# Third unit of split FFN weights in the down weights' buffers, the next FFN's second split halved into the tail, unread products between FFNs left out

### What does this kernel compute?

```python
def swiglu(h, w_gu, w_down):
    gate, up = jnp.split(h @ w_gu, 2, axis=-1)
    return (jax.nn.silu(gate) * up) @ w_down
...
x = x + 0.5 * swiglu(rmsnorm(x, ffn1_norm[i]), ffn1_w_gu[i], ffn1_w_down[i])
```

### What was edited?

Unit 2 of every FFN's up weights is split into the buffers of the down weights (`gu_buffers`), which are free at the start of an FFN once the FFN before it has ended; it no longer waits for unit 0's buffer. In return the first down units are split in block 1, after unit 2 has been read: units 0 to 3 all there, where before block 0 split units 0 and 1. In the last block, the upper split of the next FFN's second unit stands ahead of the split of the activations, and its lower split is made in two halves around the last activation and down splits, and no longer within the addition to x. `spin(6)` (12 matmul records, one 128x128 float32 product being two) is left out ahead of FFNs 2, 4 and 6, which follow on another FFN.

```diff
--- before.py
+++ after.py
@@ -373,8 +373,6 @@
     def scale_next(dve, at, q):
 
         then = next_step(at)
-        if q == 1 and is_ffn(at) and is_ffn(then):
-            gu_lower_dve(dve, at, NFT + 1)
         if then["kind"] == "final":
             return
         if then["kind"] == "ffn" and then["n"] in (CTX_FFN, CTX_FFN + 1):
@@ -605,6 +603,17 @@
     def sides(ap):
         return ap.rearrange("p (s r) -> p s r", s=2)
 
+    THIRD = 2
+
+    def gu_buffers(f):
+
+        if f % NFT == THIRD:
+            return down_all(down_hi), down_all(down_lo)
+        return gu_hi[:, f % GU_SLOTS, :], gu_lo[:, f % GU_SLOTS, :]
+
+    def down_all(w):
+        return w[:, 0:GU // D, :].rearrange("p a d -> p (a d)")
+
     def unit_freed(f):
 
         b, half = divmod(f, 2)
@@ -624,20 +633,27 @@
         if j % 2 == 0:
             act.wait_ge(load_done[g % RING], count(48 * (g // RING + 1), it, 48))
         if f >= GU_SLOTS:
-            act.wait_ge(up_done, count(unit_freed(f - GU_SLOTS), it, 4 * RING))
-        nc.scalar.activation(sides(gu_hi[:, f % GU_SLOTS, :]), gu_raw(g, j), ACT.Copy).then_inc(gu_upper, 1)
+            if f % NFT != THIRD:
+                act.wait_ge(up_done, count(unit_freed(f - GU_SLOTS), it, 4 * RING))
+            elif at["ffn"]:
+                act.wait_ge(down_done, NFT * at["ffn"])
+        nc.scalar.activation(sides(gu_buffers(f)[0]), gu_raw(g, j), ACT.Copy).then_inc(gu_upper, 1)
 
     def down_upper_act(act, at, j, it=None):
         g, f = at["load"] + j // 2, NFT * at["ffn"] + j
-        if f >= UPB:
+        if j < UPB:
+            act.wait_ge(up_done, unit_freed(NFT * at["ffn"] + THIRD))
+        else:
             act.wait_ge(down_done, count(f - UPB + 1, it, 2 * RING))
         nc.scalar.activation(down_hi[:, f % UPB, :], down_raw(g, j), ACT.Copy).then_inc(down_upper, 1)
 
-    def gu_lower_dve(dve, at, j, it=None):
+    def gu_lower_dve(dve, at, j, it=None, sides_=slice(0, 2)):
         g, f = at["load"] + j // 2, NFT * at["ffn"] + j
+        upper, lower = (sides(w)[:, sides_, :] for w in gu_buffers(f))
         dve.wait_ge(gu_upper, count(f + 1, it, 2 * RING))
-        nc.vector.tensor_tensor(sides(gu_lo[:, f % GU_SLOTS, :]), gu_raw(g, j), sides(gu_hi[:, f % GU_SLOTS, :]),
-                                ALU.subtract).then_inc(gu_lower, 1)
+        ins = nc.vector.tensor_tensor(lower, gu_raw(g, j)[:, sides_, :], upper, ALU.subtract)
+        if sides_.stop == 2:
+            ins.then_inc(gu_lower, 1)
 
     def down_lower_dve(dve, at, j, it=None):
         g, f = at["load"] + j // 2, NFT * at["ffn"] + j
@@ -694,7 +710,7 @@
                 pe.wait_ge(h_split, NQ * at["ffn"] + 2 * t + half + 1)
             elif half == 0:
                 pe.wait_ge(a_parts, count(f0 + 2 * (b - 1) + t + 1, it, 2 * RING))
-            w_u, w_l = columns(gu_hi[:, f % GU_SLOTS, :]), columns(gu_lo[:, f % GU_SLOTS, :])
+            w_u, w_l = (columns(w) for w in gu_buffers(f))
             dst = ps[:, UP_BANK + t, :]
             for n in range(KD // 2):
                 k = half * (KD // 2) + n
@@ -754,8 +770,10 @@
             else:
                 pe.wait_ge(ctx_ready, 3)
                 spin(24, 2)
+        elif last_step(at) in MIXERS and at["n"] < 8:
+            spin(6)
         elif at["n"] < 8:
-            spin(6)
+            pass
         else:
             pe.wait_ge(x_ready, NQ * (at["update"] - 1) + 3)
             spin(12, 2)
@@ -862,21 +880,23 @@
         def block(b, it=None):
             if b:
                 a_upper_of(b - 1, it)
-            down_upper_act(act, at, 2 * b, it)
+                down_upper_act(act, at, 2 * b - 2 if b == 1 else 2 * b, it)
             if 2 * b + 2 < end:
                 gu_upper_act(act, at, 2 * b + 2, it)
+            if b == 1:
+                down_upper_act(act, at, 1, it)
             silu_of(b, 0, it)
             silu_of(b, 1, it)
             if b == 0 and at["n"] >= 8:
                 gate_act(act, at)
+            if 2 * b + 3 < end:
+                gu_upper_act(act, at, 2 * b + 3, it)
             if b == NCH - 1:
                 a_upper_of(b, it)
+            if b == 1:
+                down_upper_act(act, at, 2, it)
+            if b:
                 down_upper_act(act, at, 2 * b + 1, it)
-                if 2 * b + 3 < end:
-                    gu_upper_act(act, at, 2 * b + 3, it)
-                return
-            gu_upper_act(act, at, 2 * b + 3, it)
-            down_upper_act(act, at, 2 * b + 1, it)
 
         for b in range(PEEL):
             block(b)
@@ -928,19 +948,28 @@
             u = 2 * ((b - PEEL) % RING)
             if b:
                 a_lower_of(b - 1, it)
-            down_lower_dve(dve, at, 2 * b, it)
+                down_lower_dve(dve, at, 2 * b - 2 if b == 1 else 2 * b, it)
             if sums is not None:
                 mod_tile_dve(dve, at, u, sums)
             if 2 * b + 2 < end:
                 gu_lower_dve(dve, at, 2 * b + 2, it)
+            if b == 1:
+                down_lower_dve(dve, at, 1, it)
             product(b, 0, it)
             product(b, 1, it)
             if b == NCH - 1:
+                if 2 * b + 3 < end:
+                    gu_lower_dve(dve, at, 2 * b + 3, it, slice(0, 1))
                 a_lower_of(b, it)
                 down_lower_dve(dve, at, 2 * b + 1, it)
+                if 2 * b + 3 < end:
+                    gu_lower_dve(dve, at, 2 * b + 3, it, slice(1, 2))
                 return
             gu_lower_dve(dve, at, 2 * b + 3, it)
-            down_lower_dve(dve, at, 2 * b + 1, it)
+            if b == 1:
+                down_lower_dve(dve, at, 2, it)
+            if b:
+                down_lower_dve(dve, at, 2 * b + 1, it)
             if sums is not None:
                 mod_tile_dve(dve, at, u + 1, sums)
```

### What does the profiler show before the change?

One profiled execution on the slowest core, in us unless ns is written; L12 is line 12 of the kernel. 1 busy time (PEld: TensorE's weight loads), 2 busy tenths in 40 slices (PEclk: granted clock), 3 DMA queues, 4 the chain that ended last, 5 costly groups with the idle time before them and its releaser, 6 DMA issues.

```text
span 3850.1 us, 46107 instructions
## 1 busy us (share of the span) xinstructions
PE 3735.1 (97%) x18052; PEld 3058.6 (79%) x18052; DVE 2156.8 (56%) x2916; ACT 1391.0 (36%) x1903; POOL 258.1 (7%) x322
## 2 busy tenths in 40 slices
PE   7999999999999999999998999999999999999999
PEld 6888878888687875888888788888888588888687
DVE  5745477671476755676745577555424555541254
ACT  3423244441444434444322244444311444431143
POOL 0001200000000001000003200000000100000000
PEclk9999999999999999999998999999999999999999
DMA  8742077663476643666632276454521355463443
GB/s 284 236 146 94 1 257 240 224 223 132 153 249 205 235 162 133 239 234 226 212 109 83 80 239 223 168 193 164 184 84 50 115 187 174 165 209 112 164 164 109
DMA packets 453524, 660.43 MB, mean 172 GB/s; under 512 B 15288, under 2 KB 385299, under 8 KB 452904
## 3 DMA queue, kind: packets, MB, share of 16 engines
q1 hardware_dynamic: 432280, 579.48, 44.4%
q0 software_dynamic: 21072, 78.56, 6.3%
HBM read 656.94 MB, written 2.00 MB: 171 GB/s over the span
## 4 chain that ended last, share of the span: by engine, by line
PE 93%; DVE 3%; ACT 2%; issue 1%; SPq 0%; POOL 0%; DMA 0%; POOLq 0%; ACTq 0%; DVEq 0%
PE ps L702 13%; PE ps L704 13%; PE ps L703 13%; PE ps L722 7%; PE ps L724 6%; PE ps L723 6%; PE ps L1208 4%; PE ps L1036 4%; PE ps L2892 3%; PE ps L712 2%; PE ps L1244 2%; PE ps L1412 1%; PE ps L1773 1%; PE ps L2612 1%; PE ps L2615 1%; PE ps L2889 1%
## 5 line engine op out<-in xcount | busy, mean ns | idle before, releaser
L639 DVE TENSOR_TENSOR parts<-ring,parts 128x2048 fp32r<-128x2048 f32 x286 | 654.6, 2291 | 558.1 <-ACT parts L628 558.1
L702 PE MATMUL ps<-parts 128*128 128x512 f32 x2288 | 909.8, 398 | 28.4 <-DVE silu L921 27.2
L704 PE MATMUL ps<-parts 128*128 128x512 f32 x2288 | 894.8, 391 | 0.0
L703 PE MATMUL ps<-parts 128*128 128x512 f32 x2288 | 894.2, 391 | 0.0
L628 ACT ACTIVATE parts<-ring 128x2048 fp32r<-128x2048 f32 x286 | 546.3, 1912 | 548.7 <-PE ps L704 510.5
L702 PEld LDWEIGHTS ps<-parts 128*128 128x128 f32 x2288 | 431.7, 189 | 119.5 <-DVE parts L639 33.2
L704 PEld LDWEIGHTS ps<-parts 128*128 128x128 f32 x2288 | 431.4, 189 | 92.3
L703 PEld LDWEIGHTS ps<-parts 128*128 128x128 f32 x2288 | 432.1, 189 | 85.1
L722 PE MATMUL ps<-parts 128*128 128x512 f32 x1144 | 450.3, 394 | 0.2
L724 PE MATMUL ps<-parts 128*128 128x512 f32 x1144 | 446.2, 390 | 0.0
L723 PE MATMUL ps<-parts 128*128 128x512 f32 x1144 | 445.3, 389 | 0.0
(11 more groups left out here) (430 smaller groups left out, 3995.5 us busy)
## 6 DMA issues: line engine op xcount, KB each, us to landing
ring<-in_ffn_w_gu SPq DMA_DIRECT2D x176, 1024.0 KB
ring<-in_ffn_w_in SPq DMA_DIRECT2D x110, 1024.0 KB
ring<-in_ffn_w_down SPq DMA_DIRECT2D x88, 1024.0 KB
ring<-in_ffn_w_out SPq DMA_DIRECT2D x55, 1024.0 KB
ring<-in_gdn_w_in SPq DMA_DIRECT2D x32, 1024.0 KB
arena<-in_w_mod POOLq DMA_DIRECT2D x24, 1024.0 KB, 5.8
xn<-in_w_mod POOLq DMA_DIRECT2D x24, 1024.0 KB, 7.3
arena<-in_w_mod POOLq DMA_DIRECT2D x48, 512.0 KB, 8.7
```

Of the source, the lines that this page charges most:

```text
L639: nc.vector.tensor_tensor(sides(gu_lo[:, f % GU_SLOTS, :]), gu_raw(g, j), sides(gu_hi[:, f % GU_SLOTS, :]), ALU.subtract).then_inc(gu_lowe ...
L702: nc.tensor.matmul(dst, h_u, w_u[:, :, n, :], start=(k == 0), stop=False)
L703: nc.tensor.matmul(dst, h_u, w_l[:, :, n, :], start=False, stop=False)
L704: ins = nc.tensor.matmul(dst, h_l, w_u[:, :, n, :], start=False, stop=(k == KD - 1))
```

### How long did it take before?

| | |
|---|---|
| time, median of 3 | 3852.8 us (3849.97 to 3853.48) |
| profiled execution | 3851.78 us, span 3850.1 us |
| PE busy | 3735.1 us (97%) |
| DVE busy | 2156.8 us (56%) |
| ACT busy | 1391.0 us (36%) |
| granted TensorE clock | 0.99 |
| chain that ended last | PE 93%; DVE 3%; ACT 2% |
| L639 (lower split of up units) | 286 times, mean 2291 ns |
| L628 (upper split of up units) | 286 times, mean 1912 ns |
| L645, L634 (the same of down units) | 286 times each, mean 1221 and 1057 ns |
| DMA | 660.43 MB, mean 172 GB/s |

### Did it help?

Run time went down by 1.1%.

The kernel after took 3809.14 us (median of 4 runs, 3806.54 to 3810.37) beside 3852.17 us for the kernel before: a ratio of 0.9888, 95% interval 0.9871 to 0.9905, or 43.0 us less. The same kernel, timed a second time, took 3802.66 us beside 3853.88 (0.9867, 0.9852 to 0.9882), 51.2 us less. Forecast were 3823 us, with a range of 3815 to 3837.

What follows compares the result with a forecast made beforehand. TensorE was taken to bound the kernel, with a hole in every FFN. 3852.8 - 27 (hole) - 4.4 (unread products) = 3821 us, taken as 3823 for tight splits; range 3815 to 3837.

Steps and rivals of the forecast that it cites:

- The main cause: First product of an up-projection quarter in every FFN: TensorE's wait, 13 times at most 2.1 us, should close, 27 us.
- The halved split: End of an FFN, residual sum: the norm holds the chain, so nothing counted for moving it, perhaps 0.2 us lost per border.
- The unread products: Three borders between FFNs: 12 products take 1.45 us of TensorE each time; leaving them out saves 4.4 us.
- tight splits: Should give back a little, above all where gated FFNs load ScalarE more: 3823 us taken instead of 3821.
- unit 3: FFN up weights: VectorE split ends at 707.75, wanted by TensorE at 709.2, so it still fits by some 1.4 us.
- the second down split: Moved into block 1 behind unit 2's release: counted ready about 1 us before TensorE asks for it.
- a late load of the fourth chunk: Ring slot given back later in every FFN: if the load came 7.5 us late, 3919 us; held unlikely, DMA queues idle.

### Why was the prediction wrong?

**The main cause was seen rightly and priced too low.** In the kernel before TensorE waited 2.1 us in every one of the 13 FFNs (the hole) because the third unit of split weights had to wait for the first unit's buffer. With the third unit in the down weights' buffers that wait is gone everywhere (27.2 us of waits to none), and this is what moved the time: with that part alone the kernel took 3816.92 us against 3853.10, 36.2 us less of the 43 that the whole change gave (51 in a second timing). The forecast took its idle time, 13 x 2.1 = 27 us, for the price. The 13 FFNs, each from its first up product to its last down product, became 38.8 us shorter. The step that failed is "the hole should close: 13 x 2.1 = 27 us": two things belong to it that are not in the line of the waits.

- *The restart.* The first product behind the hole cost 0.47 us on the chain for the usual 0.23. So the eight FFNs in which the clock stayed full each gained 2.30 to 2.40 us, not 2.1: about 3 us in all 13.
- *The clock.* In five of the 13 FFNs the granted clock stood at 0.5 (1.2 GHz for 2.4) for 3.4 us, from between 0.1 us before and 1.4 us after TensorE resumed from the hole, which cost 1.6 to 1.7 us each, 8.1 us. With the old hole filled by unread products, so that nothing else about the order changed, all five were gone and the kernel took 3846.54 us against 3853.10. The page's mean clock, 0.99 before and after, gives no sign of them. The Trainium skill, TensorE: Matmul & The Clock Gate, Terms, puts the penalty of a lowered clock at about the throttled time x (1 - K/N), K/N being the granted share: an estimate of 3.4 x 0.5 = 1.7 us. The traces agree, with 1.60 to 1.67 us.

**The halved split was priced at nothing, and that was wrong.** The change also moves the split of the next FFN's second unit out of the addition to x at the end of an FFN. The forecast held that the norm, not this split, kept the border between two FFNs, and feared 0.2 us lost. With the halved split alone the kernel took 3848.64 us against 3853.10, 4.5 us less, and the borders were 6.7 us shorter by the trace, of which 1.6 us is a halved stretch before FFN 11 that was also missing in a kernel with this split unmoved. The norm did hold the border, but it was itself late because of the split: GpSimd's first operation on the row sums took 1.51 us beside VectorE's 2.28 us split, and 0.30 us where no split ran beside it. The 1.5 us stood in the chain of the kernel before, on an operation of 128 numbers, and went into the forecast as the norm's own price. The Trainium skill, SBUF — State Buffer, SBUF: two separate sides, says that a VectorE operation with two SBUF inputs and a GpSimd operation that reads SBUF take a shared port pair exclusively, and that the later one waits for the whole of the earlier. The trace agrees: the GpSimd operation began 0.9 us after the split had begun and ended 0.2 us after the split's end.

**The unread products** were priced at 4.4 us. Left out alone they brought 3.5 us (3850.34 against 3853.88) and their borders shrank by 3 x 1.34 = 4.0 us. This term was about right. With them put back into the changed kernel it took 3807.07 us, between its own two timings without them (3809.14 and 3802.66), so only the traces show the 4.0 us there.

**What should have been given back was not.** The forecast kept 2 us for tight splits. The splits that come next were in time: unit 3, the fourth, was ready 1.3 us before it was wanted (forecast 1.4) and the second down split about 1.4 us (forecast 1). The strongest way to the other side, a late load of the fourth chunk, cost nothing: counted from the first turned rows of FFN 2, the load was issued 27.4 us in (706.4 against 679.0) where before it was 22.0 (708.9 against 686.9), so 5.4 us later for the 7.5 that was feared, and TensorE still waited for split weights only once, 0.4 us. Two readings in the forecast were off by 0.1 us, with nothing resting on it: the time from the first split of unit 2 until TensorE resumed is 4.7 us (700.59 to 705.31), not 4.8, and the time at which unit 3 would be wanted 709.3, not 709.2.

**The sum.** By the traces of the two kernels: inside the FFNs 38.8, at the borders 10.8 (products left out 4.0, halved split 5.1, the halved stretch before FFN 11 1.6), start -0.9, mixers -3.4, together 45.2 us of span (the parts are rounded). The forecast had 31.4 of it before its 2 us of caution. The even mixer gave back 8.0 us by halved clock. Of these, 6.4 are one stretch of 27.3 us in place of 13.7, and they are not of the change: the same kernel in a second trace had 13.7 us there, and it took 3802.66 us in that timing. The other 1.6 are a stretch of 3.4 us that both traces of the changed kernel have and the one of before has not; whether it is of the change is not shown. Two of the parts bring more together than alone: third unit and halved split 46.0 us (3807.07 against 3853.10), singly 36.2 and 4.5, together 40.7. With the third unit alone, three borders between FFNs had a halved stretch, at which the wait of 0.6 us for the turned rows and 16 products of one column stand just ahead; with the halved split added that wait is gone, and so are the stretches. That the wait alone brings them is not shown: the same wait at the same borders had no halved stretch behind it in three other kernels, nine borders in all.

What stays open is why five, five and eight of 13 equal holes were followed by a halved clock in three kernels, and why the even mixer's stretch is now 13.7 and now 27.3 us. Nothing was tried on either.

### What carries over to other kernels?

The price of a hole in TensorE is not its idle time alone: look at the granted clock in the stretch right behind each of the holes, in stretches of a few us, since the page's mean hides it, and add the slow restart. Where a small operation on another engine takes several times as long as its twins elsewhere in the trace (here 1.51 for 0.30 us), it may be waiting for something: look at what runs beside it before calling it the chain's limit. A buffer that is idle for the first microseconds of a stage can take the one unit that would have to wait, if what moves behind it still has slack; here 1.3 us was enough.

### What did the runs show of the hardware that was not expected?

- A 2.1 us hole in an otherwise full TensorE was followed by 3.4 us of halved clock in 18 of 39 cases (one trace each of three kernels with 13 FFNs): in FFNs 4 and 6 in all three, in others in one or two of them. With the hole filled or closed it was none of 65 (five traces).
- A wait of only 0.6 us, with 16 products of one column behind it, was followed by 3.4 us of halved clock at all three such borders of the kernel with the third unit alone, and at none of the nine in the kernel before, the one with the hole filled and the one with the products left out alone.
- GpSimd's first operation of the norm, on 128 numbers, took 1.51 us at all four borders of the kernel before where a 2.28 us split with two SBUF inputs was running on VectorE, 0.68 to 0.86 us beside shorter VectorE operations, and 0.30 to 0.32 us in nearly all other places. Beside the half of a split, 1.2 us on VectorE, it took 1.24 us at two borders of the changed kernel.
- Halved stretches of the mixers vary for one and the same kernel: 27.3 and 13.7 us for the longest in the even mixer, 13.7 and 20.5 us together in the first gdn mixer, over two traces of after. The kernel before, with nothing changed, lay between 3846.96 and 3857.45 us in 21 runs. A part of the change that is worth 4 us can't be read from two single runs.
